# Products of the identity with itself on TensorE ahead of norms, projections, expert loops and attention

## What was changed

A helper issues a number of products of the 128x128 identity with itself, each started afresh, into a piece of PSUM that nothing reads. It is called before the first wait of TensorE in each norm (24), and after the transposes of each tile but the last (8); at the start of the output projections (40), of the latent projections (24) and of attention (50); and in the expert layer before the wait for the table (24) and before the first gathered rows are turned (16). The norm gets a PSUM tile for it; the other stages use a bank that is written afresh later. None of the products waits for anything or signals anything, and TensorE executes its instructions in their order.

```diff
+def idle_products(pe, out, ident, count):
+
+    for _ in range(count):
+        pe.matmul(out, ident[:], ident[:], start=True, stop=True)
...
 norm_modulate
+        spare = k.ps(ctx, "spare", [P, P])
...
         def _(pe):
+            idle_products(pe, spare[:], ident, 24)
             for i in range(n):
                 pe.wait_ge(h_ready, i + 1)
...
                 mm.then_inc(h_turned, 1)
+                if i < n - 1:
+                    idle_products(pe, spare[:], ident, 8)
...
 project_out
         def _(pe):
+            idle_products(pe, acc[:, 7, 0:P], ident, 40)
             for j in range(2):
...
 experts
+            idle_products(pe, bank[:, 5, 0:P], ident, 24)
             pe.wait_ge(table_f_ready, 1)
             for way in range(2):
                 mm = pe.transpose(small_ps[:, way * book.blocks:(way + 1) * book.blocks], table_f[:, way],
                                   ident[0:book.blocks, 0:book.blocks])
             mm.then_inc(table_turned, 1)
+            idle_products(pe, bank[:, 5, 0:P], ident, 16)
             turn_rows(0, 0, first=True)
...
 latent_up
         def _(pe):
+            idle_products(pe, bank[:, 1, 0:P], ident, 24)
             for m, (what, t) in enumerate(items):
...
 attention
+            idle_products(pe, out_ps[:, 0:P], ident, 50)
             for r in range(R):
                 turn_head(0, 0, r, first=True)
```

More of the change, by code:

```diff
@@ L668, in _, with project_out @@
             head(H - 1, more=False)
-def project_out(k, kt, w, gate_row, mod_dram, x_sb, tiles, oT=None, oT_dram=None, x_dram=None):
+def project_out(k, ident, kt, w, gate_row, mod_dram, x_sb, tiles, oT=None, oT_dram=None, x_dram=None):
     nc = k.nc
@@ L1729, in _, with latent_up @@
                     normalise_low(u - 3)
-def latent_up(k, qaT, kvaT, q_sb, kv_sb, rq, rk):
+def latent_up(k, ident, qaT, kvaT, q_sb, kv_sb, rq, rk):
     nc, a = k.nc, k.a
@@ L2120, in latent_attention @@
             kv_sb = k.sb(heads, "kv", [P, T, MH * (NOPE + MV)])
-            latent_up(k, qaT, kvaT, q_sb, kv_sb, rq, rk)
+            latent_up(k, ident, qaT, kvaT, q_sb, kv_sb, rq, rk)
             attention(k, ident, q_sb, kv_sb, rq, rk, krT, oT)
-        project_out(k, MH, k.a["mla_w_o"][0], (1, 2), mod_dram, x_sb, list(range(TC, T)), oT=oT)
+        project_out(k, ident, MH, k.a["mla_w_o"][0], (1, 2), mod_dram, x_sb, list(range(TC, T)), oT=oT)
 def shape_constants():
@@ L2183, in build @@
             retention(k, ident, hT, hT_lo, oT_dram, x_sb, raw, ret_consts)
-        project_out(k, VW // P, a["ret_w_o"][0], (0, 2), mod_dram, x_sb, list(range(T)), oT_dram=oT_dram, x_dram=(a["ctx"], a["x"]))
+        project_out(k, ident, VW // P, a["ret_w_o"][0], (0, 2), mod_dram, x_sb, list(range(T)), oT_dram=oT_dram, x_dram=(a["ctx"], a["x"]))
         books = [Book(k, ctx, "0", T), Book(k, ctx, "1", TL)]
```

## The program it belongs to

```python
def moe_ffn(h, router_w, router_bias, w_gu, w_down, sh_gu, sh_down):
    s = jax.nn.sigmoid((h @ router_w).astype(jnp.float32))      # the router
    ...                                                         # top 8 of 64 experts, weights w
    gu = lax.ragged_dot(h[tok], w_gu, sizes)
    g, u = jnp.split(gu, 2, axis=-1)
    y = lax.ragged_dot(jax.nn.silu(g) * u, w_down, sizes)
    ...
for i in range(DEPTH):
    h_l = modulate(rmsnorm(x, norm_mix[i]), sh_ml, sc_ml)
    ...                                                         # mixer: 0 retention, 1 latent attention
    x = x + g_ml * out_l                                        # out_l ends with o @ w_o
    f_l_in = modulate(rmsnorm(x, norm_ffn[i]), sh_fl, sc_fl)
    x = x + g_fl * lax.map(moe, f_l_in)
```

## Where the time went without the edit

| what | value |
|---|---|
| time, median of 3 runs | 3555.95 us |
| the profiled execution's own time | 3554.54 us |
| its span | 3552.8 us |
| TensorE matmul busy | 3011.2 us (85%), 15207 instructions |
| VectorE busy | 2093.6 us (59%) |
| ScalarE busy | 1664.7 us (47%) |
| DMA, mean over the span | 207 GB/s |
| granted TensorE clock, mean | 0.922 of full speed |

### One profiled run, no edit

How to read it: one execution, slowest core, us unless ns; L and a number is a source line. 1 busy time by engine, 2 the same in 40 slices (tenths; PEclk the granted TensorE clock), 3 DMA queues, 4 the chain that set the end, 5 groups by cost and what they waited for, 6 DMA issues and landing times. The chain is left out here.

```text
span 3552.8 us, 43767 instructions
## 1 busy us (share of the span) xinstructions
PE 3011.2 (85%) x15207; PEld 2292.8 (65%) x15207; DVE 2093.6 (59%) x2123; ACT 1664.7 (47%) x1794; POOL 975.9 (27%) x788
## 2 busy tenths in 40 slices
PE   7859999999979778999999963778878599999992
PEld 2259697887948636877777852434445388777771
DVE  6741323222133357988888868342234599888896
ACT  5432222221221106878777851213321388778781
POOL 0000000000000053466655533222300434556550
PEclk9979999999989688999999986888987799999996
DMA  8742121121023309999999967100012599999995
GB/s 313 255 148 60 43 60 36 55 60 43 25 97 134 118 2 361 402 379 379 387 389 374 398 264 291 51 5 0 0 53 88 204 381 372 360 374 372 358 357 229
DMA packets 193034, 735.21 MB, mean 207 GB/s; under 512 B 35030, under 2 KB 73128, under 8 KB 133416
## 3 DMA queue, kind: packets, MB, share of 16 engines
q1 hardware_dynamic: 141948, 634.24, 47.8%
q0 software_dynamic: 44032, 84.06, 6.2%
q10 hardware_dynamic: 6960, 15.57, 1.1%
HBM read 711.32 MB, written 89.52 MB: 225 GB/s over the span
## 5 line engine op out<-in xcount | busy, mean ns | idle before, releaser
L1325 DVE TENSOR_TENSOR gu_lo<-raw_gu,gu_hi 128x2048 fp32r<-128x2048 f32 x288 | 660.0, 2292 | 111.7 <-ACT gu_hi L1267 109.6
L1267 ACT ACTIVATE gu_hi<-raw_gu 128x2048 fp32r<-128x2048 f32 x288 | 551.9, 1917 | 254.2 <-DMA raw_gu<-in_exp_w_gu 253.9
L80 PE MATMUL bank<-gu_hi,xT_hi 128*128 128x512 f32 x1152 | 468.6, 407 | 6.2 <-DVE gu_lo L1325 6.1
L82 PE MATMUL bank<-gu_hi,xT_lo 128*128 128x512 f32 x1152 | 455.6, 396 | 0.0
L81 PE MATMUL bank<-gu_lo,xT_hi 128*128 128x512 f32 x1152 | 454.5, 395 | 0.0
L80 PE MATMUL bank<-w_hi,hT_hi 128*128 128x256 f32 x1536 | 437.1, 285 | 17.1 <-issue 10.0
L81 PE MATMUL bank<-w_lo,hT_hi 128*128 128x256 f32 x1536 | 432.0, 281 | 0.0
L82 PE MATMUL bank<-w_hi,hT_lo 128*128 128x256 f32 x1536 | 431.9, 281 | 0.0
L879 POOL MEMSET nowhere<- 128x224 uint32 (+1 forms) x2 | 0.5, 272 | 1354.0 <-POOLq L192 1354.0
L1162 POOL DMA_INDIRECT rows<-h,from_row x144 | 322.3, 2238 | 122.5 <-POOL from_row L1159 120.8
L1329 DVE TENSOR_TENSOR down_lo<-raw_down,down_hi 128x2048 fp32r<-128x2048 f32 x144 | 330.1, 2293 | 39.6 <-ACT down_hi L1271 27.8
(11 more groups left out here) (293 smaller groups left out, 5401.2 us busy)
## 6 DMA issues: line engine op xcount, KB each, us to landing
raw_gu<-in_exp_w_gu SPq DMA_DIRECT2D x288, 1024.0 KB, 15.3
raw_down<-in_exp_w_down SPq DMA_DIRECT2D x144, 1024.0 KB, 14.6
ring<-in_ada_w SPq DMA_DIRECT2D x24, 2048.0 KB, 10.7
picked<-y SPq DMA_DIRECT2D x20, 2048.0 KB, 13.4
w<-in_ret_w_in SPq DMA_DIRECT2D x32, 1024.0 KB, 5.8
raw_wo<-in_ret_w_o SPq DMA_DIRECT2D x8, 1024.0 KB, 5.4
raw_oT<-oT SPq DMA_DIRECT2D x4, 1536.0 KB, 7.9
h<-h SPq DMA_DIRECT2D x10, 512.0 KB, 2.6
```

The costliest lines, as they stand in the source:

```text
L80: pe.matmul(out, hi, w_hi, start=first, stop=False)
L82: return pe.matmul(out, lo, w_hi, start=False, stop=final)
L1267: act.activation(gu_hi[:, j, s * HK:(s + 1) * HK], raw_gu[:, j, s], ACT.Copy).then_inc(gu_hi_ready[s], 1)
L1325: dve.tensor_tensor(gu_lo[:, j, at], raw_gu[:, j, s], gu_hi[:, j, at].bitcast(F32), ALU.subtract).then_inc(gu_ready[s], 1)
```

## Timing with the edit

The edit hardly moved the run time (+0.29%).

| what | before | after |
|---|---|---|
| time, median of 10 runs each | 3557.61 us (3549.55 to 3565.86) | 3565.91 us (3556.74 to 3576.95) |
| ratio | 1 | 1.0029, 95% interval 1.0017 to 1.0041 |
| profiled execution's own time, its span | 3554.54 us, 3552.8 us | 3556.74 us, 3555.0 us |
| mean granted TensorE clock | 0.922 | 0.941 |

A forecast was written before the change was run, and what follows sets the result against it. Products were taken to help only by having TensorE at full clock when critical work arrives. Gains of 5 + 1.5 + 2 less 5 us of cost gave 3.5 us less: 3552.5 us, range 3540 to 3563.

The forecast's parts named there:

- The late table: Expert layers' start: 24 products delay the table's transposes, gathers and whole loop some 2.5 us in both layers, costing 5 us.
- The router: Router products of both layers, at half clock before: running at full clock after the norm's products gains 5 us together.
- The first half of the argument: Norm ahead of the router: 8 products, about 1.8 us, fill TensorE's 1.33 us idle between transposes, so the clock rises.
- The second half: Router: full clock holding gives 10 us in the first layer, some 6 in the second; falling early, 3 us each.
- The latent projections: Start of the latent projections, at half clock after 9.6 us of waiting: 24 products should warm them, gaining 1.5 us.
- The norm ahead of retention and the second output projection: Products in the norm before retention and at the second output projection may give 2 us together.
- The first output projection and attention: Products at the start of these two stages end long before the wait does, and give nothing.
- A slow end: Clock never holds into the router while both tables and each half-clock norm tile come late: 3564 us; slower overall 0.18.

## Looking back

### Why the time rose by 8 us where 3.5 us less were forecast

The main cause: 24 products of the identity stand in TensorE's stream ahead of the two table transposes with which each expert layer begins, and these wait for nothing else for longer than 3.3 us. Put into the kernel before by themselves they cost 15.8 us (ratio 1.0040, interval 1.0026 to 1.0053); moved behind the transposes, with all other products kept, no cost of them can be seen and the kernel took 3549.40 us, 16.5 us less than the change as made and 0.17% under the kernel before.

**The late table, forecast as 5 us in both layers, is the step that failed.** The mechanism was foreseen: the transposes, the gathers and the loop start late. Its size was three times too small (5 us against 15.8), for the two reasons below. The term was also not what its own figures gave: 4 to 5 us of products less the 3 us of wait that they fill is 1 to 2 us a layer, where 2.5 was taken.

- A product was priced like one transpose, 0.22 us at half clock. Two fp32 operands make two matmul instructions: 0.43 us at half and 0.22 us at full clock. So 24 products ran for 7.8 us, from 0.14 us behind the block's start, and the transposes came 7.91 us behind it instead of 3.10: 4.8 us late, not 2.5 (5.1 in the second layer). The sign of it stood in the profile of before: the router's 48 products of the first layer (6 tiles of 8) are 96 records there, and the forecast called those records "96 products". The Trainium skill, page "FP8 and Floating Point Precision", section "TensorE Precision Notes", says that true fp32 makes 4 passes through the array. The trace agrees: 0.224 us for 128 columns at 2.4 GHz is 4.2 clock periods a column.
- A late start grows on its way. The first gathered rows came 20.31 us behind the block's start instead of 14.34, 6.0 us late, and 6.8 us late in the second layer. One place where it grew stands in the profile: the late gathers are issued while VectorE makes the low parts of the first weights, and beside it the first layer's first gather issue on GpSimd took 2.16 us instead of 1.08 and the next index copy 1.62 us instead of 0.19. Behind that, the expert loops, from their first issue to the first issue of combining, were 7.3 and 9.5 us longer (784.0 to 791.3, 701.6 to 711.1). Nothing later in the loops gave it back: with the 24 alone the rows were 6.8 and 9.3 us late and the loops 7.6 and 11.5 us longer. The loops without the 24 vary themselves, in four profiles from 784.0 to 787.8 us and from 699.4 to 707.7 us. Why the loss grows further behind the rows was not isolated.

The Trainium skill, page "TensorE: Matmul & The Clock Gate", section "The mechanism", states that matmuls start and end strictly in program order. This trace agrees, and it is what makes filler dangerous: VectorE had the table ready 3.3 us behind the block's start, and the transposes stood behind 48 instructions that nobody needed.

**The router, forecast to gain 5 us over both layers, gave nothing that could be measured.** With the norms' products alone the kernel took 3553.62 us, ratio 0.9998 (0.9985 to 1.0010). The first half of the argument was right: the clock rose within the norm, on the first eight products, and stayed full to the norm's end (the forecast feared a fall there, and none came). Those eight took 3.41 us, not the 1.8 forecast, so the second tile was turned later than before; the faster tiles behind it made that up. The second half failed: the clock fell 2 us into the router in the changed kernel and just as the router began with the norms' products alone, and then stayed at half through more than 16 us of back-to-back work. In the four profiles with the norms' products the router gained 0.0 to 1.9 us in the first layer (20.71 us without them) and 0.1 to 1.9 us in the second (13.89 us without them), and the norm ahead of it took up to 1.3 us longer. Here filler ahead of the router could not keep it at the full clock.

**The latent projections, forecast at 1.5 us, came about as said.** The stage took 87.7, 87.3 and 88.6 us in the profiles with the products, and 89.2, 89.3 and 89.0 without, 1.3 us less in the mean. That reading is from the profiles; these products were not run by themselves.

**The norm ahead of retention and the second output projection, forecast at 2 us together, were half right.** The projection took 57.0 to 58.8 us with, and 59.2 to 59.4 without. Of the norm no gain is seen: together with retention it took 852.9 to 856.4 us with, and 851.6 and 853.4 without.

**The first output projection and attention, forecast at nothing.** For the projection that held: it starts at half clock after a wait of 4.57 us, and took 151.0 us against 150.9. For attention the reason given, that the products end long before the wait does, was wrong, again by the price of a product: they took 13.72 us and ended 0.9 us short of the wait's end (at half the price, an estimate, some 8 us short). The first transposes ran at full clock, yet the first scores ran at half clock again, so the forecast of nothing, as far as the profiles bear it out, is luck. Attention took 255.4, 255.5 and 264.6 us with the products and 261.1, 257.2 and 257.3 us without: the profiles can't tell a gain from the stage's own variation.

**A slow end was named, and lay near for another reason.** The forecast gave 3564 us for a clock that never holds into the router, with both tables and each norm tile late, and ended its range at 3563. Measured were 3565.91 us. But the norms' products cost nothing that could be measured, and the tables made all of the loss, so the nearness of that figure is luck.

The sum: 16 us of cost against some 6 us of gains elsewhere, by the run with the products moved (3549.40 against 3555.05 us, interval of the ratio 0.9971 to 0.9995), leaves about 10 us, where 8 were measured.

### What to carry to other kernels

Filler on an engine that executes in order is a wait put in front of whatever comes next. Place it only behind the instruction that others wait for, and size it by records in the profile, at both levels of the clock, so that it ends before the awaited data comes; here 24 misplaced products at the head of each expert layer outweighed all the gains. And ask of the work to be warmed whether it holds the full clock by itself: the router's unbroken stretch ran at half clock before, and filler ahead of it bought 0 to 1.9 us a layer.

### What the runs showed of the hardware that was not expected

- A product of two fp32 operands shows as two matmul records of 0.11 us at full clock (0.22 us at half); an fp32 transpose of the same shape shows as one.
- TensorE's clock fell in the midst of unbroken work: in the router's products, 96 instructions of 64 columns each, with the engine shown as 100% busy, it went from 1.00 to 0.50 about 2 us in and did not rise again while they lasted. In the norm just before, with transposes and products of the identity in turn, it had stayed at 1.00.
- In the two profiles where the table was held back, GpSimd's index copies (128 elements) that started beside one of VectorE's 2.3 us instructions (128x2048 elements) took 1.62 to 2.15 us instead of 0.19 and ended within 0.1 us behind it. Of the four gather issues that overlapped such an instruction three took 2.16 to 2.48 us instead of 1.08. No run changes this overlap alone, so its cause is not shown.
- Stages whose code is the same in all kernels vary: conditioning took 175.2 to 182.4 us over six profiles. Differences of a few us between single profiles can't be laid on a change without a look at the stage they come from.
